# A shorter pair search and one more VectorE-turned block per three rounds in a hybrid encoder block with product-key experts

**Trace summary.** One profiled execution on the slowest core, in us unless ns is written; L12 is line 12 of the kernel. 1 busy time (PEld: TensorE's weight loads), 2 busy tenths in 40 slices (PEclk: granted clock), 3 DMA queues, 4 the chain that ended last, 5 costly groups with the idle time before them and its releaser, 6 DMA issues.

```text
span 1055.0 us, 20427 instructions
## 1 busy us (share of the span) xinstructions
PE 1032.4 (98%) x6763; PEld 927.3 (88%) x6763; DVE 843.2 (80%) x1541; ACT 456.9 (43%) x658; POOL 449.9 (43%) x332
## 2 busy tenths in 40 slices
PE   8989999999999999999999999998999999999996
PEld 8878898899999999999999999834888888888885
DVE  3476457887999999888888888514999999999887
ACT  4374434544434434444444444202444454444442
POOL 3910000048888888788888888872000000000000
PEclk9999999999999999999999999999999999999998
DMA  9875679645666565977777777699888888988772
GB/s 319 245 276 205 231 263 310 221 130 101 140 140 140 140 139 140 202 169 168 167 176 173 163 173 165 139 317 301 273 270 263 270 270 267 267 275 265 244 242 97
DMA packets 153955, 223.06 MB, mean 211 GB/s; under 512 B 48448, under 2 KB 99456, under 8 KB 153920
## 3 DMA queue, kind: packets, MB, share of 16 engines
q1 hardware_dynamic: 116480, 221.17, 65.8%
q0 software_dynamic: 37440, 1.43, 9.9%
HBM read 204.59 MB, written 17.96 MB: 211 GB/s over the span
## 4 chain that ended last, share of the span: by engine, by line
PE 46%; POOL 38%; issue 8%; DVE 3%; DMA 2%; ACT 1%; SPq 0%; POOLq 0%; DVEq 0%; ACTq 0%
POOL expert_weights L507 38%; PE ps L1447 29%; PE ps L1350 14%; DMA expert_weights<-gw,cell 1%; PE ps L1239 1%; ACT w_hi L630 1%; DVE w_lo L980 1%; PE ps L1217 1%; DMA xres<-in_x_dram 0%; DVE small L751 0%; PE ps L1183 0%; PE ps L1227 0%; DMA v_raw<-in_peer_v_dram 0%; DVE v_lo L1083 0%; DVE xres L1139 0%
## 5 line engine op out<-in xcount | busy, mean ns | idle before, releaser
L507 POOL DMA_INDIRECT expert_weights<-gw,cell x256 | 412.0, 1609 | 249.9 <-DVE gw L967 165.6
L1391 PE MATMUL ps<-act_hi,uT_hi 128*128 128x256 f32 x1024 | 295.7, 289 | 0.0
L1391 PE MATMUL ps<-act_hi,uT_lo 128*128 128x256 f32 x1024 | 290.5, 284 | 0.0
L1391 PE MATMUL ps<-act_lo,uT_hi 128*128 128x256 f32 x1024 | 290.2, 283 | 0.0
L716 ACT ACTIVATE v_hi<-v_raw 128x512 fp32r<-128x512 f32 x256 | 147.8, 625 | 208.7 <-PE ps L1447 161.0
L1391 PEld LDWEIGHTS ps<-act_hi,uT_hi 128*128 128x128 f32 x1024 | 197.0, 192 | 0.0
L1391 PEld LDWEIGHTS ps<-act_lo,uT_hi 128*128 128x128 f32 x1024 | 197.0, 192 | 0.0
L1391 PEld LDWEIGHTS ps<-act_hi,uT_lo 128*128 128x128 f32 x1024 | 196.7, 192 | 0.0
L1083 DVE TENSOR_TENSOR v_lo<-v_raw,v_hi 128x512 fp32r<-128x512 f32 x256 | 165.0, 686 | 13.7 <-ACT v_hi L716 11.7
L1447 PE MATMUL ps<-v_hi,hid_hi 128*128 128x512 f32 x464 | 144.9, 392 | 4.3 <-DVE hid_lo L1100 4.2
L1447 PE MATMUL ps<-v_lo,hid_hi 128*128 128x512 f32 x464 | 144.2, 391 | 0.0
(11 more groups left out here) (167 smaller groups left out, 1441.5 us busy)
## 6 DMA issues: line engine op xcount, KB each, us to landing
v_raw<-in_peer_v_dram SPq DMA_DIRECT2D x152, 512.0 KB, 4.4
u_raw<-in_peer_u_dram SPq DMA_DIRECT2D x68, 512.0 KB
u_raw<-in_peer_u_dram SPq DMA_DIRECT2D x240, 128.0 KB
w_raw<-in_w_in_dram SPq DMA_DIRECT2D x8, 2048.0 KB, 9.0
expert_weights<-zeros SPq DMA_DIRECT2D x16, 1024.0 KB, 11.8
g_in<-expert_weights SPq DMA_DIRECT2D x104, 128.0 KB, 3.4
w_raw<-in_peer_wq_dram SPq DMA_DIRECT2D x4, 2048.0 KB, 10.7
w_raw<-in_w_out_dram SPq DMA_DIRECT2D x2, 2048.0 KB, 9.2
```

The costliest lines, as they stand in the source:

```text
L507: pool.indirect_dma_start(out=table_cells, out_offset=bass.IndirectOffsetOnAxis(ap=cell[:, t, k:k + 1], axis=0), in_=gw[:, t, k:k + 1], in ...
L1391: ins = pe.matmul(ps[:, bank, 0:T], (uT_hi, uT_hi, uT_lo)[part][:, slot, k, :], (act_hi, act_lo, act_hi)[part][:, k, :], start=(k == 0 and ...
```

**Old kernel.**

- time, median of 3 runs: 1057.58 us (1056.67 to 1060.58)
- the profiled execution's own time, its span: 1056.79 us, 1055.0 us
- TensorE (PE) busy: 1032.4 us (98%)
- VectorE (DVE) busy: 843.2 us (80%)
- ScalarE (ACT) busy: 456.9 us (43%)
- GpSimd (POOL) busy: 449.9 us (43%)
- share of the chain that ended last: PE 46%, POOL 38%
- 256 scatters (line 507): 412.0 us busy, 1609 ns each
- 60 VectorE turns (line 1048): 130.0 us, 2166 ns each

**Task.**

```python
def peer_layer(x, wq, subkeys1, subkeys2, u_tab, v_tab):
    ...
        v1, i1 = lax.top_k(s1, PEER_TOPK)      # 16 of 128 keys, for each of 8 heads
        v2, i2 = lax.top_k(s2, PEER_TOPK)
        cand = (v1[..., :, None] + v2[..., None, :]).reshape(PEER_BLOCK, PEER_HEADS, PEER_TOPK * PEER_TOPK)
        vals, pos = lax.top_k(cand, PEER_TOPK)
        e1 = jnp.take_along_axis(i1, pos // PEER_TOPK, axis=-1)
        e2 = jnp.take_along_axis(i2, pos % PEER_TOPK, axis=-1)
        ids = e1 * PEER_N_KEYS + e2
        g = jax.nn.softmax(vals, axis=-1)
        a = jnp.einsum('td,thkd->thk', xt, u_tab[ids])
        hid = (jax.nn.gelu(a.astype(jnp.float32)) * g).astype(xt.dtype)
        return jnp.einsum('thk,thkd->td', hid, v_tab[ids])
```

**Modification.** The 16 best of 256 rank pairs (a, b) have (a+1)(b+1) <= 16. The search now holds row 0 with its 16 columns and rows 1 to 15 with 8 columns each, 136 pairs, and three small operations in the route turn a position back into its row and column. The blocks that TensorE transposes ahead of the rounds go from 48 to 44, and the rounds from 20 to 21, in seven cycles of three: in a cycle TensorE transposes two blocks and VectorE turns ten. The four fills that come first use blocks whose `H` is computed early, and the others wait for the last gelu. The constant that spaces the splits among the picks goes from 3.0 to 2.3.

```diff
--- before.py
+++ after.py
@@ -26,15 +26,21 @@
 PH = 8
 NK = 128
 TOPK = 16
+HALF = TOPK // 2
+PAIRS = TOPK + (TOPK - 1) * HALF
 SLOTS = PH * TOPK
 ALPHA = 2.0 ** 0.25
 EPS = 1e-5
 LOWEST = -3.0e38
 MASKED = -1.0e30
 NB = NK
-NPRE = 48
+NPRE = 44
 GROUP = 4
 ROUNDS = (NB - NPRE) // GROUP
+CYCLE = 3
+CYCLES = ROUNDS // CYCLE
+TURNS = (3, 3, 4)
+TURNED = (0, 3, 7)
 BODY = 4
 AHEAD = 2
 FILLS = 24
@@ -83,7 +89,7 @@
          (1, 2, 8, 16), (0, 4, 0, 16), (1, 3, 0, 16), (0, 5, 0, 16), (1, 4, 0, 16), (0, 6, 0, 16), (1, 5, 0, 16),
          (0, 7, 0, 16), (1, 6, 0, 16), (1, 7, 0, 16)]
 MOST_HEADS = 2
-PICK_COST = (1.5, 1.5, 3.0)
+PICK_COST = (1.5, 1.5, 2.3)
 
 
 def lookup_cost(heads):
@@ -179,8 +185,9 @@
     topv = sb("topv", [P, TB, PH, 2, TOPK], 105 * K1)
     topi = sb("topi", [P, TB, PH, 2, TOPK], 107 * K1, U32)
     topf = sb("topf", [P, TB, PH, 2, TOPK], 109 * K1)
-    cand = sb("cand", [P, 2, TOPK * TOPK], 111 * K1)
-    cand2 = sb("cand2", [P, TOPK * TOPK], 113 * K1)
+    cand = sb("cand", [P, 2, PAIRS], 111 * K1)
+    cand2 = sb("cand2", [P, PAIRS], 113 * K1)
+    past = sb("past", [P, TB, PH, TOPK], 128 * K1)
     sc2 = sb("sc2", [P, NK], 114 * K1)
     cv = sb("cv", [P, TB, PH, TOPK], 115 * K1)
     cpos = sb("cpos", [P, TB, PH, TOPK], 116 * K1, U32)
@@ -357,7 +364,7 @@
             sp.dma_start(g_in[:, slot, P:T], table[bass.ds(b * P, P), P:T]).then_inc(s[f"g_in{slot}"], 16)
 
         def load_fill(f):
-            b, place = f + FILL_BLOCK, f % GROUP
+            b, place = FILL_BLOCK + (f - GROUP) % FILLS, f % GROUP
             sp.dma_start(g_fill[:, place, :], table[b * P:(b + 1) * P, 0:P]).then_inc(s[f"g_fill_in{place}"], 16)
             load_v(b, place)
 
@@ -378,18 +385,29 @@
         sp.wait_ge(s["u_read"], NPRE)
         for k in range(1, GROUP):
             load_u_squares(block_of(NPRE + k), k)
-        with sp.Fori(0, ROUNDS - 1) as i:
-            sp.wait_ge(s["u_read"], i + (NPRE + 1))
-            load_u(GROUP * i + block_of(NPRE + GROUP), 0)
+        def next_round(j, r):
+
+            b = CYCLE * GROUP * j + block_of(NPRE + GROUP * (r + 1))
+            if r < 2:
+                sp.wait_ge(s["u_read"], 2 * j + (NPRE + r + 1))
+            else:
+                sp.wait_ge(s["u_turned"], sum(TURNS) * j + TURNED[2])
+            (load_u_squares if r == 1 else load_u)(b, 0)
             for k in range(1, GROUP):
-                sp.wait_ge(s["u_turned"], (GROUP - 1) * i + k)
-                load_u_squares(GROUP * i + block_of(NPRE + GROUP + k), k)
+                sp.wait_ge(s["u_turned"], sum(TURNS) * j + (TURNED[r] + k))
+                load_u_squares(b + k, k)
+
+        with sp.Fori(0, CYCLES - 1) as j:
+            for r in range(CYCLE):
+                next_round(j, r)
+        for r in range(CYCLE - 1):
+            next_round(CYCLES - 1, r)
 
         sp.wait_ge(s["scattered0"], 16 * SLOTS)
-        sp.wait_ge(s["u_read"], NPRE + ROUNDS)
+        sp.wait_ge(s["u_turned"], sum(TURNS) * (CYCLES - 1) + TURNED[2])
         load_fill(0)
         for k in range(1, GROUP):
-            sp.wait_ge(s["u_turned"], (GROUP - 1) * (ROUNDS - 1) + k)
+            sp.wait_ge(s["u_turned"], sum(TURNS) * (CYCLES - 1) + TURNED[2] + k)
             load_fill(k)
         for f in range(GROUP, FILLS):
             sp.wait_ge(s["fill_done"], f - GROUP + 1)
@@ -696,18 +714,20 @@
                 round_turned(1, 1)
             gelu(n, n % 2, block_of(n))
 
-        def main_step(i, k, tail):
-
+        def main_step(j, r, k, tail):
+
+            turned = sum(TURNS) * j + TURNED[r]
             if k < 2:
-                round_turned((GROUP - 1) * i + (k + 2), k + 2)
+                round_turned(turned + (k + 2), k + 2)
             elif not tail:
-                if k == 2:
-                    round_uT(i + (NPRE + 1), 6, uT_hi[:, 0])
+                if k == 3:
+                    round_turned(sum(TURNS) * j + (sum(TURNS) + 1 if r == 2 else TURNED[r + 1] + 1), 1)
+                elif r == 1:
+                    round_turned(sum(TURNS) * j + TURNED[2], 0)
                 else:
-                    round_turned((GROUP - 1) * i + GROUP, 1)
-            else:
-                pass
-            gelu(GROUP * i + (NPRE + k), 4 + k % 2, GROUP * i + block_of(NPRE + k))
+                    round_uT(2 * j + (NPRE + (r + 2) // 2), 6, uT_hi[:, 0])
+            n = GROUP * r + NPRE + k
+            gelu(CYCLE * GROUP * j + n, 4 + k % 2, CYCLE * GROUP * j + block_of(n))
 
         def round_v(m, k, landed):
 
@@ -717,11 +737,13 @@
                                ACT.Copy).then_inc(s["v_hi_done"], 1)
 
         act.wait_ge(s["route_done"], len(BATCHES))
-        with act.Fori(0, ROUNDS - 1) as i:
+        with act.Fori(0, CYCLES - 1) as j:
+            for r in range(CYCLE):
+                for k in range(GROUP):
+                    main_step(j, r, k, False)
+        for r in range(CYCLE):
             for k in range(GROUP):
-                main_step(i, k, False)
-        for k in range(GROUP):
-            main_step(ROUNDS - 1, k, True)
+                main_step(CYCLES - 1, r, k, r == CYCLE - 1)
 
         for k in range(BODY):
             round_v(k, k, 16 * (FILLS // GROUP) + 16)
@@ -891,9 +913,11 @@
             else:
                 ch.wait()
                 c = cand[:, t, :]
-                a = free(topv[:, t, h, 0, :], (1, TOPK), (0, TOPK))
-                b = free(topv[:, t, h, 1, :], (0, TOPK), (1, TOPK))
-                ch.step(dve.tensor_tensor(c.rearrange("p (a b) -> p a b", a=TOPK), a, b, ALU.add))
+                first, second = topv[:, t, h, 0, :], topv[:, t, h, 1, :]
+                ch.step(dve.tensor_scalar(c[:, 0:TOPK], second, first[:, 0:1], None, ALU.add))
+                ch.step(dve.tensor_tensor(c[:, TOPK:PAIRS].rearrange("p (a b) -> p a b", b=HALF),
+                                          free(first, (1, TOPK - 1), (0, HALF), start=1),
+                                          free(second, (0, TOPK - 1), (1, HALF)), ALU.add))
                 ch.wait()
                 top16(cv[:, t, h, :], cpos[:, t, h, :], c, cand2[:])
 
@@ -923,9 +947,9 @@
             best = free(cv[:, t0, h0, :], (SLOTS, t1 - t0), (TOPK, heads), (0, TOPK))
             dve.tensor_tensor(g4, cv[:, ts, hs, :], best, ALU.subtract).then_inc(s["soft_in"], 1)
             flat = cpos[:, ts, hs, :].rearrange("p t h k -> p t (h k)")
-            ch.step(dve.tensor_scalar(chalf[:, 0, ts, hs, :].rearrange("p t h k -> p t (h k)"), flat, 4, None,
+            ch.step(dve.tensor_scalar(chalf[:, 0, ts, hs, :].rearrange("p t h k -> p t (h k)"), flat, 3, None,
                                       ALU.logical_shift_right))
-            ch.step(dve.tensor_scalar(chalf[:, 1, ts, hs, :].rearrange("p t h k -> p t (h k)"), flat, TOPK - 1, None,
+            ch.step(dve.tensor_scalar(chalf[:, 1, ts, hs, :].rearrange("p t h k -> p t (h k)"), flat, HALF - 1, None,
                                       ALU.bitwise_and))
             ch.step(dve.tensor_copy(topf[:, ts, hs].rearrange("p t h f k -> p t (h f k)"),
                                     topi[:, ts, hs].rearrange("p t h f k -> p t (h f k)")))
@@ -933,6 +957,13 @@
             for f in range(2):
                 ch.step(dve.tensor_copy(chalff[:, f, ts, hs, :].rearrange("p t h k -> p t (h k)"),
                                         chalf[:, f, ts, hs, :].rearrange("p t h k -> p t (h k)")))
+            ch.wait()
+            rows, columns = (chalff[:, f, ts, hs, :].rearrange("p t h k -> p t (h k)") for f in range(2))
+            beyond = past[:, ts, hs, :].rearrange("p t h k -> p t (h k)")
+            ch.step(dve.tensor_scalar(beyond, rows, 1.0, float(HALF), ALU.is_equal, ALU.mult))
+            ch.wait()
+            ch.step(dve.tensor_tensor(columns, columns, beyond, ALU.add))
+            ch.step(dve.tensor_scalar(rows, rows, 1.0, 0.0, ALU.subtract, ALU.max))
             ch.wait()
             for t in range(t0, t1):
                 for f, dst in enumerate((e1f, e2f)):
@@ -1055,26 +1086,32 @@
                               uT_hi[:, slot].rearrange("p a b -> p (a b)").bitcast(F32), ALU.subtract) \
                 .then_inc(s["uT_lo_done"], 1)
 
-        with dve.Fori(0, ROUNDS) as i:
-            n = GROUP * i + NPRE
-            for k in range(1, GROUP):
-                before = 8 * NPRE if k == 1 else 0
-                turn(n + k, k, 16 * NQ * i + (before + 16 * NQ))
-                if k == 1:
-                    rest_uT(n, 6, 0)
-                else:
-                    rest_turned(n + (k - 1), k - 1)
-            rest_turned(n + (GROUP - 1), GROUP - 1)
-
-        def fill_hidden(f, place, landed):
+        with dve.Fori(0, CYCLES) as j:
+            for r in range(CYCLE):
+                n = CYCLE * GROUP * j + (NPRE + GROUP * r)
+                for k in range(1, GROUP):
+                    before = 8 * NPRE if k == 1 else 0
+                    turn(n + k, k, 16 * NQ * CYCLE * j + (before + 16 * NQ * (r + 1)))
+                    if k == 1 and r < 2:
```

(36 more changed lines are left out.)

**Effect.** The kernel now needs 0.82% more time.

| | before | after |
|---|---|---|
| time, median | 1057.58 us (5 runs, 1056.5 to 1060.58) | 1066.55 us (5 runs, 1064.64 to 1067.96) |
| ratio to before, 95% interval | | 1.0082 (1.0066 to 1.0099) |
| profiled execution: its time, its span | 1056.79, 1055.0 us | 1066.55, 1064.6 us |
| TensorE busy | 1032.4 us | 1025.3 us |
| GpSimd busy | 449.9 us | 462.1 us |

What follows compares the result with a forecast made beforehand. The prediction took GpSimd's 256 scatters to end last before the output blocks, with TensorE waiting. Its terms, 0.4 - 2 - 1 + 0.5 = -2.1 us, gave 1055.5 us, range 1050 to 1060.5.

Steps and rivals of the forecast that it cites:

- The scatters of GpSimd were taken to keep their pace: GpSimd's 256 scatters filling the weight table: not sped up, only their start at 223.64 off by about 0.4 us.
- TensorE's expert inputs were to end 9.5 us earlier: TensorE before the fills: 10 fewer transposes per expert block end the inputs near 667 us; the 9.5 us turn idle.
- The fills were to run from 667 to 712 us: TensorE's 24 fills after the expert inputs: from about 667 to 712 us instead of 679.1 to 725.
- The search was to be absorbed ahead of the first scatter: First head's pair search, about 0.6 us shorter: absorbed because the first route waits behind a weight split, at 216.08.
- the route to take 0.4 us more: Route before the first scatter: three new small operations put its start at 223.64 off by about 0.4 us.
- The last scatter was to land 2 us faster: End of GpSimd's scatters: with the fills' transfers over, 2 us less for the last scatter's 5.71 us.
- 1 us less for the loads behind it: Expert block loads queued behind the last scatter's wait: 1 us less, as the fills' transfers are over.
- 0.5 us lost to the clock: TensorE before the outputs: the longer idle stretch may cost about 0.5 us in its clock.
- The rival of slower: Extra turned block's 128 KB pieces and TensorE's longer idle stretch scatters, drop clock: about 1064 us; chance of slower 0.06.

**Why the prediction was wrong.**

**The scatters of GpSimd were taken to keep their pace; they lost 9.7 us.** This is the step that failed. The prediction put the end on GpSimd's 256 scatters, which was right, and then let nothing but their start change (0.4 us). From the first to the last scatter's start it took 504.36 us instead of 494.70. The main cause of the slower time is that a scatter which begins while VectorE subtracts two SBUF tiles (to make the low part of a turned block) waits until the subtraction is over. A scatter that takes 1.55 us took 2.1 to 2.4 us then. With the tenth turned block of each cycle of three rounds such meetings became more frequent: in one cycle of 36.36 us (from the long scatter at 470.50 us to that at 506.86) 18 scatters start and four of them wait, 2.02 us per scatter; before, in two rounds (24.85 us, from 484.35 to 509.20) 13 scatters start and two wait, one of them only 0.12 us, 1.91 us per scatter. The busy time of the scatters rose from 412.0 to 424.2 us, less 2.6 us of smaller gaps. Two runs show the cause: with the tenth turned block taken out of the changed kernel the time went to 1056.32 us; with all ten kept, but the first operand of the subtraction read from PSUM at the same length, it went to 1048.15 us and no scatter between 440 and 700 us was long. The number of such subtractions rose from 60 to 70, and the time lost in them between 450 and 660 us from 6.2 to 18.3 us. It is the order of the work that counts: VectorE now runs two turned blocks in 6.34 us (subtractions at 470.27 and 476.61), and three scatters with one wait take 6.42 us (470.50 to 476.92), so for three waits in a row the two stay nearly in step. That the near equality of these two periods keeps them together is argued from the rows; no run varied it.

The signs stood in the trace of before: scatters of 2.2 us came every 24.85 us, each begun 0.4 us into such a subtraction, as the timelines of GpSimd and then of VectorE before show:

```profile
484.35 2.21 POOL L507 DMA_INDIRECT expert_weights<-gw,cell  x1 [0.30 <-issue]
486.87 1.67 POOL L507 DMA_INDIRECT expert_weights<-gw,cell  x1 [0.30 <-issue]
...
509.20 2.20 POOL L507 DMA_INDIRECT expert_weights<-gw,cell  x1 [0.30 <-issue]
```

```profile
483.92 1.22 DVE L1053 TENSOR_TENSOR uT_lo<-uT_raw,uT_hi 128x1024 fp32r<-128x1024 f32 x1
...
508.76 1.21 DVE L1053 TENSOR_TENSOR uT_lo<-uT_raw,uT_hi 128x1024 fp32r<-128x1024 f32 x1
```

A wait of this kind has no row in the waits, because no semaphore carries it; it is hidden in the duration of the waiting instruction. The Trainium skill, page "SBUF — State Buffer", section "Who interferes with whom", says that a VectorE instruction with two SBUF inputs contends with a GpSimd instruction that reads SBUF, through a shared read interface. This case's traces agree: of the scatters begun between 440 and 700 us in the subtraction with two SBUF inputs 25 of 26 were held (the other had 0.06 us of it left), of those begun in the form with one SBUF input none of 40, and the scatter reads its offsets and values from SBUF. Of VectorE's two-port modes the same section says that whoever issues first gets the shared ports for the whole instruction and the other is fully blocked. For this subtraction the traces show one direction alone: a subtraction begun within a scatter took 1.21 us (at 473.44 us), no longer than others. How much a hold of this kind costs depends on how often the two engines' rhythms meet.

**TensorE's expert inputs were to end 9.5 us earlier, and all of it to become idle time.** The stage became 8.9 us shorter: from the start of the first product to the end of the last it took 427.4 us before and 418.5 after. It began 2.2 us later, so it ended at 672.6 us instead of 679.3, and not near 667 (the prediction's own row, 679.1 less 9.5, gives 669.6). With the subtraction's first input read from PSUM the kernel took 1057.75 us without the change and 1048.15 with it, so 9.6 us less, once the scatters no longer set the end. In the changed kernel it did become idle time; the idle stretch before the outputs grew from 3.75 to 16.28 us.

**The fills were to run from 667 to 712 us.** They ran from 674.8 to about 721 us. In the changed kernel the first load of a fill waited for the first token half's scatters, and these were stretched like the others: it went out at 670.70 us, and at 655.46 with the subtraction's one input in PSUM. In the kernel before, where it went out at 662.14 us, the wait that ended last was that for TensorE's last transposes (eight from 660.89 us on), not the scatters as the prediction had it.

**The search was to be absorbed ahead of the first scatter, and the route to take 0.4 us more.** From the start of the weight split to the first scatter it is 7.56 us before and 8.07 after, so 0.5 us, as predicted. The split itself started 2.16 us later, 1.5 us of which is TensorE on the lower of its two clocks, 1.2 GHz: in the chain of waits the same 84 products took 10.31 us before and 11.80 after. These windows of TensorE after (busy, granted clock, DMA share, GB/s) show a granted clock of 0.61 and 0.54 from 196 to 200 us. TensorE had idled 1.79 us between 192 and 196 us; in the kernel before it idled 1.80 us there and kept a granted clock of 1.00:

```profile
194.00:196.00 2.00, 0.58 (x5) 1.00 0.25 96
196.00:198.00 2.00, 2.00 (x14) 0.61 0.04 8
198.00:200.00 2.00, 2.00 (x12) 0.54 0.00 0
```

That is one execution. Of the eight kernels' profiled executions four show such a stretch of 3.4 us at the lower clock and four, the kernel before among them, do not, after the same idle time of 1.79 to 1.80 us; the changed kernel with the subtraction issued in two halves has none and started its scatters at 222.91 us. So I count it as no part of the change; what decides it is not shown.

**The last scatter was to land 2 us faster with the fills' transfers over.** It landed 2.74 us faster (2.97 instead of 5.71 us). Right, and the only part of the forecast gain that came. The other runs fit the reason given: where the fills had ended before the last scatter started, it landed in 2.93 to 3.02 us (three kernels), and where they still ran, in 4.31 to 5.71 us (three kernels).

**1 us less for the loads behind it, and 0.5 us lost to the clock.** From landing to the end it is 330.95 us before and 330.96 after; both terms came out as nothing. The clock did fall while TensorE idled, as the windows of TensorE after show:

```profile
730.00:735.00 5.00, 0.00 (x0) 0.50 0.21 12
735.00:740.00 5.00, 2.95 (x7) 0.50 0.92 288
740.00:745.00 5.00, 5.00 (x17) 0.74 1.01 377
```

but the first output block at half clock (737.05 to 742.42) only filled the time in which the next block's v load, its rounding and its products with the weights were still under way. That block could start 8.68 us after the landing before (732.73) and 8.78 after (742.42).

**The rival of slower.** The rival that the prediction gave, transfers in 128 KB pieces that stretch the scatters, had the right engine and the right sign, and a wrong cause: with the same transfers and one SBUF input less the stretch was gone.

**What to carry to other kernels.**

When GpSimd's instructions set the end, put its timeline beside VectorE's before moving work to VectorE, and ask of each VectorE instruction whether both inputs lie in SBUF and where it starts in GpSimd's rhythm. A chain that names an engine says that its pace counts; look at the spread of its durations (here 1543 to 3592 ns at a median of 1545), for that spread holds waits that no list of waits shows (not all of them of this kind: the longest scatter, at 236 us, took 3597 ns also with the subtraction's first input read from PSUM). Work taken from an engine gives time back only once the other chain that ends at the same wait is shorter too: here the 9.6 us from TensorE's shorter work were worth nothing until the scatters were freed, and the freed scatters were worth nothing without them.

**What the runs showed of the hardware.**

- The hold depends on where the inputs lie, not on how long VectorE is busy: the subtraction with one input in PSUM took 1202 ns against 1206, and held none of the 40 scatters begun in it between 440 and 700 us. Turns of 2166 ns held none of the 67 scatters that began in them alone in the changed kernel.
- Two whole subtractions in a row did not hold a scatter through both. In the changed kernel two ran from 482.96 us in 2.44 us, the second 0.02 us behind the end of the first, and the scatter begun at 483.23 us took 2.34 us, so 0.79 us more, with 0.92 us left of the first: the first alone held it. Six scatters between 440 and 700 us met such a pair, and none was held more than 0.81 us.

```profile
483.23 2.34 POOL L525 DMA_INDIRECT expert_weights<-gw,cell  x1 [0.30 <-issue]
```

```profile
482.96 2.44 DVE L1084 TENSOR_TENSOR uT_lo<-uT_raw,uT_hi 128x1024 fp32r<-128x1024 f32 x2
```

- With the subtraction issued as two of half the size, in whose records the second half begins 0.07 us or more before the first ends, 20 of 24 scatters begun in a first half were held through both, and the scatters lost as much time as before (17.6 against 18.3 us in all).
- The hold is decided close to the scatter's beginning. The added time was 0.11 to 0.13 us less than what was left of the subtraction (0.87 of 1.00 us, 0.76 of 0.88). With the tenth turned block taken out a subtraction that began 0.03 us after a scatter (454.46 and 454.43 us) still held it, for 2.65 us in all, while one that began 0.06 us after a scatter (445.24 and 445.18 us) did not. Subtractions that began later within a scatter did not lengthen it.
